# Scaling h one slot later in the output projection, and four issues moved, in a hybrid decoder block

### What is the reference?

```python
def hybrid_mixer(...):
    proj = jnp.einsum('bld,de->ble', xn, w_in)          # (B, L, 2560)
    q, k, v, u = jnp.split(proj, ...)
    attn = sliding_window_attention(rotary(q), rotary(k), v, sinks)   # window 128
    y = s5_ssm(u, ...)                                  # diagonal complex state space
    z = jax.nn.gelu(y)
    ssm = z * jax.nn.sigmoid(jnp.einsum('blc,ce->ble', z, w_glu) + b_glu)
    mixed = jnp.concatenate([rms_norm(attn, g_attn_out), rms_norm(ssm, g_ssm_out)], axis=-1)
    return jnp.einsum('blc,cd->bld', mixed, w_o)

def reference(...):
    mix = hybrid_mixer(rms_norm(x, g_pre_mix), ...)
    h = x + rms_norm(mix, g_post_mix)
    ff = swiglu(rms_norm(h, g_pre_ffn), w_gate, w_up, w_down)
    return h + rms_norm(ff, g_post_ffn)
```

### What does the change do?

`h_norm` of tile tt runs one slot later on VectorE (at cb = 0 after the row sum of the next tile, in place of cb = 3), and the DMAs that hang on it move too; the waits count accordingly. The gpm vector is loaded by POOL in two halves rather than by SyncE in one. SyncE issues the first three loads of u before the second K store. POOL issues the casts of w_o three steps later and those of w_glu two.

```diff
--- before.py
+++ after.py
@@ -1092,6 +1092,8 @@
                 ve.wait_ge(p_op, S + 1)
                 if S == 0:
                     ve.wait_ge(d_gp, 16)
+                if S == 2:
+                    ve.wait_ge(d_glu, 32)
                 if cb in (0, 2) and tt >= 1:
                     ve.wait_ge(v_xr, 4 * tt - 2 + cb // 2)
                 tt_(out=Ab[:, cs], in0=ps[:, cb % 2, :], in1=gpm[:, cs], op=ALU.mult).then_inc(v_ab, 1)
@@ -1337,8 +1339,8 @@
                     row_sum(tt)
                 if tt >= 0 and cb == 1:
                     residual(tt, 1)
-                if tt >= 0 and cb == 3:
-                    h_norm(tt)
+                if tt >= 1 and cb == 0:
+                    h_norm(tt - 1)
                 if S == 59:
                     for n in range(5):
                         weight_sum(0, n)
@@ -1579,7 +1581,7 @@
 
             def out_rstd(tt):
                 r = sc(26 + tt % 2)
-                se.wait_ge(v_xr, 4 * tt + 1)
+                se.wait_ge(v_xr, max(1, 4 * tt))
                 act(out=r, in_=sc(24 + tt % 2), func=AF.Ln, bias=sva[:, 1, tt:tt + 1]).then_inc(a_hr, 1)
                 se.wait_ge(a_hr, 5 * tt + 1)
                 act(out=r, in_=r, func=AF.Exp, scale=-0.5).then_inc(a_hr, 1)
@@ -1942,10 +1944,10 @@
                     load_h(1, 8, 64)
                 if S == 29:
                     load_h(2, 9, 80)
-                if 9 <= S <= 24:
-                    cast_wo(S - 9)
-                if S in (26, 27, 28, 29):
-                    cast_glu(S - 26)
+                if 12 <= S <= 27:
+                    cast_wo(S - 12)
+                if S >= 28:
+                    cast_glu(S - 28)
             ge.wait_ge(p_pj, 96)
             ge.dma_start(out=wglu[0][:, :, :], in_=w_glu[0].rearrange("p (c n) -> p c n", c=4)).then_inc(d_glu, 16)
             for n in range(48, 80):
@@ -1969,6 +1971,10 @@
                 if n in (18, 20):
                     ge.wait_ge(v_gm, 16)
                     load_wo(6 + (n - 18) // 2)
+            ge.wait_ge(p_gl, 32)
+            for i, s in enumerate((d_gp, d_glu)):
+                cs = slice(1024 * i, 1024 * i + 1024)
+                ge.dma_start(out=gpm[:, cs], in_=gvecs[1:2, cs].partition_broadcast(128)).then_inc(s, 16)
             for S in range(64):
                 z = 48 + S
                 if z - 1 in SC and z - 1 >= 48:
@@ -2067,7 +2073,7 @@
                     sy.wait_ge(v_gm, 32)
                 else:
                     sy.wait_ge(d_hs[tt % 2], 16 * (tt // 2))
-                    sy.wait_ge(v_xr, 4 * (tt - 2) + 4)
+                    sy.wait_ge(v_xr, 4 * (tt - 2) + 5)
                 dma(out=xrs[tt % 2][:, :], in_=x[tsl(tt), :]).then_inc(d_xr[tt % 2], 16)
 
             def store_h(tt):
@@ -2075,7 +2081,7 @@
                 dma(out=hscr[tsl(tt), :], in_=xrs[tt % 2][:, :]).then_inc(d_hs[tt % 2], 16)
 
             def turn_h(tt):
-                sy.wait_ge(v_xr, 4 * tt + 4)
+                sy.wait_ge(v_xr, 4 * tt + 5 if tt < 15 else 64)
                 dma(out=hnT[:, :, tsl(tt)], in_=hn[:, :], transpose=True).then_inc(d_hn, 16)
 
             def spill(i):
@@ -2146,9 +2152,9 @@
                 load_x(tt)
             turn_a(1)
             store_k(0)
-            store_k(1)
             for b8 in range(3):
                 load_u(b8)
+            store_k(1)
             for S in range(32):
                 for half in (2 * S - 2, 2 * S - 1):
                     if half >= 0:
@@ -2179,7 +2185,6 @@
                 S = z - 48
                 if S == 0:
                     sy.wait_ge(p_gl, 32)
-                    dma(out=gpm[:, :], in_=gvecs[1:2, :].partition_broadcast(128)).then_inc(d_gp, 16)
                     load_res(0)
                     dma(out=gpf[:, :], in_=gvecs[2:3, :].partition_broadcast(128)).then_inc(d_gbc, 16)
                     load_res(1)
@@ -2190,10 +2195,10 @@
                 tt, cb = S // 4 - 1, S % 4
                 if S >= 4 and cb == 1:
                     store_h(tt)
-                if S >= 4 and cb == 3:
-                    turn_h(tt)
-                    if tt + 2 < 16:
-                        load_res(tt + 2)
+                if S >= 8 and cb == 0:
+                    turn_h(tt - 1)
+                    load_res(tt + 1)
+            turn_h(14)
             store_h(15)
             turn_h(15)
             for i in range(4):
```

### What does the profiler show before the change?

How to read it: one execution, slowest core, us unless ns; L and a number is a source line. 1 busy time by engine, 2 the same in 40 slices (tenths; PEclk the granted TensorE clock), 3 DMA queues, 4 the chain that set the end, 5 groups by cost and what they waited for, 6 DMA issues and landing times.

```text
span 2590.8 us, 41080 instructions; the slowest of 8 cores (2576.5 to 2590.8 us)
## 1 busy us (share of the span) xinstructions
PE 2434.0 (94%) x12992; PEld 1195.3 (46%) x12992; DVE 1528.3 (59%) x2445; ACT 808.6 (31%) x1630; POOL 438.8 (17%) x630
## 2 busy tenths in 40 slices
PE   4988889977999989999999999999999999999998
PEld 2445668633444434444444444444444444444443
DVE  5567786575888777777777120017888777710003
ACT  5634443565666422222222000012222222200002
POOL 0135676532232000000000000000000000000002
PEclk9989899989999999999999999999999999999999
DMA  9627867545888775454454855537888654464447
GB/s 265 142 66 127 134 108 125 137 121 156 207 205 216 194 134 118 84 95 82 86 94 87 182 106 110 110 79 162 171 173 174 147 93 87 89 115 77 78 74 267
DMA packets 235007, 341.75 MB, mean 132 GB/s; under 512 B 163760, under 2 KB 172336, under 8 KB 213168
## 3 DMA queue, kind: packets, MB, share of 16 engines
q0 software_dynamic: 32400, 173.09, 37.2%
q1 hardware_dynamic: 202400, 166.05, 25.2%
HBM read 406.13 MB, written 63.96 MB: 181 GB/s over the span
## 4 chain that ended last, share of the span: by engine, by line
PE 77%; DVE 8%; issue 5%; DMA 4%; ACT 4%; POOL 1%; SPq 1%; DVEq 0%; POOLq 0%; ACTq 0%
PE ps L661 40%; PE ps L687 23%; PE ps L453 3%; PE ps L442 3%; PE ps L626 2%; DMA xt.30_72<-x 2%; PE ps L464 2%; DVE ast.25_67 L1057 1%; DVE ast.24_66 L1057 1%; DVE hn.151_193 L1118 1%; ACT hn.151_193 L1592 1%; DVE Ab.148_190 L1097 1%; DMA uscr<-ust.74_116 1%; DMA hnT.152_194<-hn.151_193 1%; DVE xr.146_188 L1109 1%
## 5 line engine op out<-in xcount | busy, mean ns | idle before, releaser
L1226 DVE TENSOR_TENSOR hf.243_285<-ps,gpo.198_240 128x512 f32<-128x512 f32 x16 | 11.1, 692 | 249.9 <-ACT junk.153_195 L1640 236.6
L661 PE MATMUL ps<-hnT.152_194,wsm.159_201 128*128 128x512 bf16 x528 | 121.1, 379 | 0.2 <-issue 0.2
L661 PE MATMUL ps<-hnT.152_194,wsm.160_202 128*128 128x512 bf16 x528 | 121.1, 379 | 0.0
L661 PE MATMUL ps<-hnT.152_194,wsm.162_204 128*128 128x512 bf16 x528 | 121.1, 379 | 0.0
L661 PE MATMUL ps<-hnT.152_194,wsm.161_203 128*128 128x512 bf16 x528 | 121.1, 379 | 0.0
L1640 ACT ACTIVATE ps<-ps 128x512 f32<-128x512 f32 x32 | 18.6, 582 | 291.9 <-DVE ev.184_226 L1219 140.6
L1163 DVE TENSOR_TENSOR wsm.162_204<-raw.158_200 128x1024 bf16<-128x1024 bf16 x110 | 74.9, 684 | 47.6 <-PE ps L687 47.6
L1640 ACT ACTIVATE junk.153_195<-ps 128x512 bf16<-128x512 f32 x16 | 9.6, 597 | 256.1 <-PE ps L687 256.1
L661 PEld LDWEIGHTS ps<-hnT.152_194,wsm.159_201 128*128 128x128 bf16 x528 | 51.5, 98 | 62.9 <-issue 1.1
L661 PEld LDWEIGHTS ps<-hnT.152_194,wsm.161_203 128*128 128x128 bf16 x528 | 51.7, 98 | 62.3
L661 PEld LDWEIGHTS ps<-hnT.152_194,wsm.162_204 128*128 128x128 bf16 x528 | 51.7, 98 | 62.3
(11 more groups left out here) (1453 smaller groups left out, 6143.9 us busy)
## 6 DMA issues: line engine op xcount, KB each, us to landing
raw.155_197<-w_gate POOLq DMA_DIRECT2D x22, 1024.0 KB, 8.1
raw.156_198<-w_up POOLq DMA_DIRECT2D x22, 1024.0 KB, 8.1
raw.158_200<-w_gate POOLq DMA_DIRECT2D x22, 1024.0 KB, 8.5
raw.157_199<-w_up POOLq DMA_DIRECT2D x22, 1024.0 KB, 8.4
woscr<-w_o POOLq DMA_DIRECT2D x16, 512.0 KB, 11.4
xr.146_188<-x SPq DMA_DIRECT2D x8, 1024.0 KB, 6.0
xr.147_189<-x SPq DMA_DIRECT2D x8, 1024.0 KB, 6.2
hscr<-xr.146_188 SPq DMA_DIRECT2D x8, 1024.0 KB, 4.5
```

Of the source, the lines that this page charges most:

```text
L661: mi = mm(ps[:, (2 + p) % 8, :], lhsT=lhs[:, c, :], rhs=rhs[:, c, :], start=(c == 0), stop=(c == 7))
```

### How long did it take before?

| | before |
|---|---|
| time, median of the runs | 2594.1 us |
| the profiled execution, time | 2592.34 us |
| its span on the slowest core | 2590.8 us |
| mean granted TensorE clock, cores of the two dies | 0.981, 0.982 |
| busy PE / DVE / ACT / POOL | 94% / 59% / 31% / 17% |
| output projection, 620 to 840 us: busy PE / DVE / ACT | 200.72 / 181.26 / 142.92 us |
| start of it, 597 to 620 us: busy PE | 16.00 us of 23 |
| input projection, 100 to 230 us: busy PE | 119.19 us of 130 |
| scan, 230 to 435 us: busy PE / POOL | 179.92 / 133.92 us |

### What happened to the run time?

Run time went up by 0.52%.

| | before | after |
|---|---|---|
| time, median | 2594.7 us | 2608.2 us |
| ratio after / before, 95% interval | | 1.0052, 1.0036 to 1.0067 |
| the profiled execution's span | 2590.8 us | 2605.2 us |

A forecast was written before the change was run, and what follows sets the result against it. TensorE was taken to set the end almost everywhere (chain of waits 77% PE). Terms: 2594.1 - 6.5 (vector) - 4 (u loads) + 18 (scaling), casts 0, = 2602 us, 8 in 10 within 2580 to 2613.

The forecast's parts named there:

- The vector's load: Norm vector at the output projection's start: issued by POOL, it lands around 598 us, taking about 6.5 us off the path.
- The u loads: First u load, in the chain at 129.58 us: starts ahead of eight small store issues, 4 us off, less if u isn't stored.
- The casts: Later casts of w_o and w_glu on POOL: off the path, effect 0.
- The scaling: h scaling behind VectorE's row sum: residual 1.4 us later, passed to PE some 15 times, +20 us, +18 in the sum.
- a catch-up: What VectorE catches up, subtracted from the scaling's +20 us; the sum uses +18.
- The strongest other side: Moved scaling falls into VectorE slack; two gains and a small part of each tile's 1.43 us go: about 2580 us; no chance given.

### Why was the prediction right?

The main cause of the measured 2608.2 us is the moved scaling of h. Put back alone, it turned the changed kernel from a ratio of 1.0052 to one of 0.9974 against the kernel before; put alone into the kernel before, it made that slower by a ratio of 1.0089. It took 19 us of the projection both ways (313.7 to 294.7 us, 300.2 to 319.25 us). Everything else of the change together gained a little, 0.26%, some 7 us where 10.5 were forecast.

Point by point:

- The vector's load: some 6.5 us were forecast to come off, because PE stood 7.00 us for it. With the scaling put back, the projection was 5.5 us shorter than before (300.2 to 294.7), and after the change PE's third slot no longer waited. Right, though no run moved this load alone.
- The u loads: 4 us were forecast. The scan's pieces started 4.85 us earlier (216.55 to 211.70 us), but up to the gated unit only 1.5 us of the medians were left (481.00 to 479.50 us as sums of the stretches), and the cores differ by more than that there. The later casts stand in the same sum: the pieces behind the scan, which wait for z, took 4.4 us longer than before (72.15 against 67.75 us), about what the u loads had gained. What the u loads give alone was not measured.
- The casts: 0 was forecast. With the casts alone put back, the medians up to the gated unit were 479.25 us against 479.50. The reason given, off the path, was wrong: late, they hold the first load of z, for which PE waited 7.7 us instead of 2.3 with the casts put back. In this pair the scan was shorter with them late (195.65 against 198.90 us), so the sum came to 0 all the same, by luck and not by the reason given; as the kernel before, with early casts, took 196.70 us for the scan, their true cost may be higher.
- The scaling: +20 us, less a catch-up, so +18, was forecast from 1.4 us on each of 15 tiles; 19 us were measured. The direction and the mechanism held: the row sum, scaling, division and residual stand in one line on VectorE, and the exponential behind them holds PE, 2.08 us instead of 1.43 us; from 640 to 836 us PE's waits at the scores grew from 16.4 to 23.6 us. Halving what stands there, with the turn and the reload left late, took the tile from 19.97 to 18.90 us and PE's wait to 0.88 us. That the late turn or reload were the cause in these slots is thereby excluded; a separate buffer for ScalarE's square, which frees it from the wait for the turn, left the 2.1 us waits there.
- That the size came out right is luck, as the sums differ. The order costs 0.82 us a tile (19.15 to 19.97), not 1.4: the first half of the residual took 1.27 us instead of 1.72, as it no longer ran beside POOL's select. On the profiled core three of ten tiles (639.05 to 842.28 us in the chain) took 1.17 us more, in stretches where the clock had fallen. Ten tiles and three falls make 11.7 of the 12.7 us that slots 0 to 48 got shorter when the scaling was put back (244.60 to 231.90). And the forecast counted 15 tiles alike, though no scores stand in the last 16 slots, the last four tiles; these lost 7.15 us in another way, of which it had nothing.
- The strongest other side, that the scaling falls into VectorE's slack and only gains remain, did not come: the slack was in the slot it was taken from. With the scaling gone from there, VectorE stood 2.32 us for PE in that slot (before, the scaling took 2.35 us in it). That slot was not quite long enough either: in the trace of before, the chain that ended last runs through the scaling in every tile (1.86 us of it at 731.02 us), and with half of the scaling moved on the tile was shorter than before, 18.90 against 19.15 us. Nor is the slack right behind the residual: with the scaling there and the square apart, the kernel was slower yet (1.0093), as the next slot's scores waited 1.93 us, and above all as the turn of h then held the turns of P (the attention weights, turned for the values) in SyncE's queue, for which PE waited 11.1 us in the projection, against 1.7 us with the separate square alone.

The fallen clock, in the windows of after (us, PE busy with instructions, granted clock, DMA share, GB/s):

```profile
core 1: us, PE busy (x), PEclk, DMA share, GB/s
680.00:700.00 20.00, 17.51 (x117) 1.00 0.85 198
700.00:720.00 20.00, 17.92 (x105) 0.91 0.70 186
720.00:740.00 20.00, 17.51 (x114) 1.00 0.85 198
```

In the stretch where eight matmuls took 3.36 us instead of 1.83 (704.60 us) the granted clock is 0.91, and two matmuls of 128x512 took 1.06 us there instead of 0.59, so for a part of this stretch the clock was at the lower of its two levels, 1.2 instead of 2.4 GHz. The stretches of the two other long tiles, 740 to 760 and 780 to 800 us, have 0.91 too. Just before the slow group, PE had waited 2.08 us at the scores. The clock fell behind some waits of that length and not behind others (720 to 740 us has one too, at 1.00), and in no 20 us window of before between 620 and 860 us, where the waits at the scores were up to 1.4 us. From 640 to 840 us the mean granted clock is 1.00 on all eight cores before, 0.96 to 0.97 on all eight after the change, and 1.00 on all eight again with the whole scaling, or half of it, put back. So the falls come with the moved scaling; that it is the longer waits that bring them is argued, not shown apart.

The loss of the last slots, in the timeline of after:

```profile
857.39 0.55 POOL L1876 DMA_DIRECT2D raw.155_197<-w_gate  x1 [8.88 <-PE ps L608]
...
859.17 9.40 SPq L2085 DMA_TRANSPOSE hnT.152_194<-hn.151_193  x1
...
870.99 1.91 ACT L1594 ACTIVATE hn.151_193<-xr.146_188 128x2048 bf16<-128x2048 f32 x1 [4.18 <-DMA hnT.152_194<-hn.151_193]
...
874.42 0.59 PE L626 MATMUL ps<-Wo.138_180,qT.3_45 128*128 128x512 bf16 x2 [3.85 <-ACT ps L1580]
```

The weight load of 1 MB is issued by POOL at 857.39 us. The turn of h, now one slot later, is issued behind it at 859.17 us and takes 9.40 us of SyncE's queue; before, it was issued 1.36 us ahead of that load and took 2.50 us:

```profile
847.38 2.50 SPq L2079 DMA_TRANSPOSE hnT.152_194<-hn.151_193  x1
...
848.74 0.60 POOL L1874 DMA_DIRECT2D raw.155_197<-w_gate  x1 [8.90 <-PE ps L608]
```

After the change ScalarE's square waits 4.18 us for the turn, and PE then 3.85 us. With the square in a buffer of its own these slots took 66.50 us instead of 69.95. That the weight load is what slows the turn is argued from the order: in the five profiled runs in which this turn came up to 1.8 us behind that load it held the queue 7.46 to 9.40 us, in the three in which it came ahead 1.60 to 2.50 us.

### What carries over to other kernels?

Before an operation is moved to a later place on a busy engine, look at what stands behind it there and which engine waits for that at the end, rather than at the wait in front of it: a short wait of an operation may cost nothing where its next consumer has slack. Where neither place takes an operation whole without a loss, cutting it in two is worth a try; half of it late took 18.90 us a tile, against 19.15 all early and 19.97 all late. Look also at what follows the operation on other queues, here a turn of h that came behind a large load or held the turns of P.

### What did the runs show of the hardware?

The 1024-column residual took 1.72 us where POOL's select ran beside it, as in the trace of before, and 1.27 us where it did not:

```profile
737.40 1.71 DVE L1109 SCALAR_TENSOR_TENSOR xr.146_188<-Ab.148_190,stat.17_59,xr.146_188 128x1024 f32<-128x1024 f32 x1 [0.53 <-ACT stat.17_59 L1585]
737.40 0.63 POOL L1856 TENSOR_SCALAR_AFFINE_SELECT Pb.131_173<-Pb.131_173 128x512 bf16<-128x512 bf16 x1
```

POOL's select, 0.63 us by itself, took 1.52 us beside the scaling after the change and 2.68 us beside the scaling that stood behind the residual. That scaling took 2.72 us itself instead of 2.35; another select was under way at its start. The page "SBUF — State Buffer" of the Trainium skill, section "SBUF: two separate sides", states that VectorE with two SBUF inputs and GpSimd hold a pair of ports exclusively against one another, the one that starts first for its whole instruction. The trace agrees: the select begun at 737.88 us, within the scaling, ends at 739.40 us, 0.49 us after the scaling's end at 738.91 us.
